# A decoder layer on one core: the first feature pair by eight plain block products, first norms tile by tile, no barrier, sooner merge weights, three operand sums on GpSimd

## The diff under test

Five things are changed. (1) `load_x` and the first norms go tile by tile: nine semaphores in place of three, the first tile's load ahead of the identity and the gain, a norm of one column for each tile, and a Sqrt at the start so that its table is there. (2) The barrier ahead of the prompt's attention is gone, and its semaphores are cleared inside `phase_attention`. (3) The merge weights are loaded behind the second block of cached keys in place of the fourth, and their splitting comes after more of the gated unit's own steps. (4) The first pair of features is computed by eight plain block products, as eight quarters of 258 tokens with 24 matmuls each, from the plain activation and weight blocks; the activation sums are first needed by the second pair, whose products come in another order. (5) Three of the eight activation sums, (4, 0), (2, 1) and (4, 1), go from VectorE to GpSimd.

```diff
@@ -507,19 +506,20 @@
             def bias_store(h):
                 sp.dma_start(g.d_bias[h, :].rearrange("(p m) -> p m", m=DIST), drow[:, h % 4, :]).then_inc(d_out, 16)
 
-            def load_x(q):
-                xv = g.x_prompt.rearrange("b (i p) d -> p (b i) d", p=P)
-                for i in range(*groups[q]):
-                    src = xv[:, i, :] if i < NT else g.x_sample.rearrange("b t d -> (b t) d")
-                    sp.dma_start(x_at[i], src).then_inc(x_in[q], 16)
-
+            def load_x(i):
+                src = g.x_prompt.rearrange("b (i p) d -> p (b i) d", p=P)[:, i, :] if i < NT else \
+                    g.x_sample.rearrange("b t d -> (b t) d")
+                sp.dma_start(x_at[i], src).then_inc(x_in[i], 16)
+
+            load_x(0)
+            sp.dma_start(g.ident[:, :], g.c_ident).then_inc(ident_in, 16)
             sp.dma_start(gain, g.g_pre_mix.partition_broadcast(P)).then_inc(gain_in, 16)
-            sp.dma_start(g.ident[:, :], g.c_ident).then_inc(ident_in, 16)
-            load_x(0)
             load_x(1)
+            load_x(2)
             load_w(0)
-            load_x(2)
             load_w(1)
+            for i in range(3, 9):
+                load_x(i)
             sp.dma_start(nci[:, :], g.c_not_causal).then_inc(nci_in, 16)
             for v in range(NU):
...
@@ -807,44 +807,44 @@
                 act.activation(xlt, ps[0:NG, 4, 0:P], ACT.Copy)
                 act.activation(x1t[:, :, :].rearrange("p t c -> p (t c)"), ps[:, 5, 0:2 * P], ACT.Copy).then_inc(last_copied, 1)
 
-            def squares(q):
-                first, last = groups[q]
-                act.wait_ge(x_in[q], 16 * (last - first))
-                for i in range(first, last):
-                    n = TILES[i][1]
-                    if i:
-                        act.wait_ge(ss_done, i)
-                    act.activation(junk[0:n, :], x_at[i], ACT.Square, accum_out=ss[0:n, i:i + 1]).then_inc(ss_done, 1)
-
-            def root(q):
-                first, last = groups[q]
-                act.wait_ge(var_done, q + 1)
-                act.activation(std[:, first:last], var[:, first:last], ACT.Sqrt).then_inc(std_done, 1)
+            def square_sum(i):
+                n = TILES[i][1]
+                act.wait_ge(x_in[i], 16)
+                act.wait_ge(ss_done, i) if i else act.wait_ge(ss_zero, 1)
+                act.activation(junk[0:n, :], x_at[i], ACT.Square, accum_out=ss[0:n, i:i + 1]).then_inc(ss_done, 1)
+
+            def root(i):
+                act.wait_ge(var_done, i + 1)
+                act.activation(std[:, i:i + 1], var[:, i:i + 1], ACT.Sqrt).then_inc(std_done, 1)
 
             def x_high(i):
                 t0, n = TILES[i]
...
@@ -1019,12 +1022,16 @@
                 dve.wait_ge(x_ready, b + 1)
                 step(dve.tensor_copy(x_last[:, b * GB:(b + 1) * GB].unsqueeze(2), xall[:, :, NC:NC + 1]))
 
-            def norms(q):
-                first, last = groups[q]
-                dve.wait_ge(ss_done, last)
-                dve.tensor_scalar(var[:, first:last], ss[:, first:last], 1.0 / D, EPS, ALU.mult, ALU.add).then_inc(var_done, 1)
-                dve.wait_ge(std_done, q + 1)
-                newton_rstd(dve, rstd[:, first:last], std[:, first:last], var[:, first:last], rstd_done, 5 * q)
+            def norm(i):
+                dve.wait_ge(ss_done, i + 1)
+                dve.tensor_scalar(var[:, i:i + 1], ss[:, i:i + 1], 1.0 / D, EPS, ALU.mult, ALU.add).then_inc(var_done, 1)
+                dve.wait_ge(std_done, i + 1)
+                newton_rstd(dve, rstd[:, i:i + 1], std[:, i:i + 1], var[:, i:i + 1], rstd_done, 5 * i)
+                if i >= 2:
+                    dve.wait_ge(h_turned, i - 1)
+                n = TILES[i][1]
+                dve.scalar_tensor_tensor(out=xn[i % 2][0:n, :], in0=x_at[i], scalar=rstd[0:n, i:i + 1],
+                                         in1=gain[0:n, :], op0=ALU.mult, op1=ALU.mult).then_inc(xn_done, 1)
 
             def x_low(i):
...
@@ -1319,7 +1327,7 @@
     return [bucket(max(n, 0)) for n in range(1024)]
 
 
-def phase_attention(nc, g):
+def phase_attention(nc, g, mix_sems):
 
     with ExitStack() as ctx:
         sb = lambda n, s, d=F32: ctx.enter_context(nc.sbuf_tensor("t_" + n, s, d))
@@ -1352,6 +1360,7 @@
             sem("ix_" + n) for n in ("qm_ready", "turned", "copied", "w", "read", "done", "ready", "summed",
                                      "taken", "step"))
         const_in = sem("const_in")
+        nc.clear_and_free_semaphores(mix_sems)
         block = ctx.enter_context(nc.Block())
         IX = 9
         ROUNDS = STOPK // 8
@@ -1762,7 +1771,7 @@
                 for q in range(2):
                     sp.dma_start(kk[:, b % 2, q, :], g.cache_k[bass.ds(pages[q], 1), :, :].rearrange(
                         "a p c -> p (a c)")).then_inc(k_in[b % 2], 16)
-                if b == 3:
+                if b == 1:
                     for m in range(2):
                         g.mw.load(sp, g, m)
             sp.dma_start(gs0[:, :], g.d_gates[:, 8, :]).then_inc(gs_in, 16)
@@ -1801,13 +1810,14 @@
             for b in range(4):
                 load_v(b)
             pool.memset(pT[:, :], 0.0).then_inc(zero, 1)
-            g.mw.low(pool, 0)
             pool.wait_ge(w_lo, 4)
             pool.wait_ge(msk_done, 1)
             y_low(0)
+            g.mw.low(pool, 0)
+            y_low(1)
             g.mw.low(pool, 1)
-            for m in range(1, 4):
-                y_low(m)
+            y_low(2)
+            y_low(3)
 
         @block.scalar
         def _(act):
@@ -1843,8 +1853,8 @@
                 sigmoid(t)
                 if t in (4, 7, 10):
                     y_high((t - 4) // 3)
-                if t in (2, 5):
-                    g.mw.high(act, (t - 2) // 3)
+                if t in (5, 8):
+                    g.mw.high(act, (t - 5) // 3)
             act.wait_ge(one_set, 1)
             act.activation(one[:, :], one[:, :], ACT.Exp)
...
@@ -2306,9 +2317,9 @@
     def rows(i):
         return tiles[i][1]
 
-    T_ORDER = [(1, 0), (3, 0), (2, 0), (1, 1), (3, 1), (2, 1), (4, 0), (4, 1)]
-    T_SPLIT = [(1, 0), (1, 1), (2, 0), (2, 1), (3, 0), (3, 1), (4, 0), (4, 1)]
-    T_HIGH = [(1, 0), (2, 0), (1, 1), (2, 1), (3, 0), (3, 1), (4, 0), (4, 1)]
+    T_SUM = [(1, 0), (3, 0), (2, 0), (1, 1), (3, 1)]
+    T_POOL = [(4, 0), (2, 1), (4, 1)]
+    T_SPLIT = [(1, 0), (3, 0), (3, 1), (2, 0), (1, 1), (2, 1), (4, 0), (4, 1)]
 
     up_v = g.w_up.rearrange("(k p) n -> p k n", p=P)
...
@@ -2360,9 +2382,12 @@
 
     def no_hi(j, o):
 
-        if isinstance(j, int) and j == 0:
-            return (1, 4, 5, 6, 7, 2, 3)[o]
-        return j * 7 + (o + 1)
+        return 4 + HIGH_1.index(o) + 1 if isinstance(j, int) and j == 1 else no_lo(j, o)
+
+    def quarter(r, s, i):
+
+        return ps[:, {(0, 0, 0): 0, (0, 1, 0): 1, (1, 0, 0): 6, (1, 1, 0): 7, (0, 0, 1): 4, (1, 0, 1): 5, (0, 1, 1): 0,
+                      (1, 1, 1): 1}[r, s, i], 0:HB]
 
     def after(j, n):
...
@@ -2456,26 +2481,49 @@
             for r in range(2):
                 pool.tensor_copy(keep[:, :, channel(j, r)], up[:, r, NP:NP + 10].unsqueeze(2)).then_inc(kept_cols, 1)
 
+        def turned_sum(n, i):
+            _, _, b21, b22 = B[i]
+            b11 = B[i][0]
+            out, a, b = {2: (b22, b22, b11), 4: (b21, b21, b22)}[n]
+            if T_POOL.index((n, i)):
+                pool.wait_ge(t_pool, T_POOL.index((n, i)))
+            pool.tensor_tensor(out, a, b, ALU.subtract).then_inc(t_pool, 1)
+
+        pool.wait_ge(t_sum, T_SUM.index((2, 0)) + 1)
+        turned_sum(4, 0)
         pool.wait_ge(xn_done, 9)
         pool.memset(up[:, :, 0:2], 0.0).then_inc(zero, 1)
-        with pool.Fori(0, NPAIR // 2) as j:
+        pool.wait_ge(t_sum, T_SUM.index((3, 1)) + 1)
+        turned_sum(2, 1)
+        turned_sum(4, 1)
+        pool.wait_ge(t_lo, 5)
+        pool.wait_ge(cp, 4)
+        pool.wait_ge(cadd, 3)
+        keep_cols(0)
+        keep_cols(1)
+        with pool.Fori(0, NPAIR // 2 - 1) as j:
             for e in range(2):
-                keep_cols(j * 2 + e)
+                keep_cols(j * 2 + (2 + e))
 
     def scalar(act):
         def high(j, o, e):
 
-            if o in (0, 5, 6):
+            if o in (0, 5, 6) or not after(j, 1):
...
@@ -2543,38 +2594,44 @@
                 high(j + 1, 6, 1 - e)
 
         def first_pair():
-
-            high(0, 1, 0)
+            def quarter_copy(r, s, i, n):
+                act.wait_ge(prod_done, n)
+                return act.activation(upv[r][:, i, s, :], quarter(r, s, i), ACT.Copy)
+
+            quarter_copy(0, 0, 0, 1).then_inc(cp, 1)
+            quarter_copy(0, 1, 0, 2).then_inc(cp, 1)
+            turned_high(1, 0)
+            act.wait_ge(lo_done, 9)
+            raw_x(8)
+            turned_high(3, 0)
+            quarter_copy(1, 0, 0, 3)
+            quarter_copy(1, 1, 0, 3).then_inc(cp, 1)
+            high(1, 1, 1)
+            turned_high(3, 1)
```

(235 more changed lines are left out.)

52 lines of the change are left out of this document (26 added, 26 removed).

## The computation

```python
h = rmsnorm(x, g_pre_mix)
q, k, v, q_idx, k_idx, w_idx, u, g_att, g_ssm = split(h @ w_in)
y_att = attend(q, k, v, q_idx, w_idx, k_idx)       # top-k sparse attention
y_ssm = ssm_branch(u, ...)                         # diagonal SSM, then a gated unit:
#   g = gelu(y);  y = g * sigmoid(g @ w_glu + b_glu)
merged = sigmoid(g_att) * (y_att @ w_att_out) + sigmoid(g_ssm) * (y_ssm @ w_ssm_out)
x = x + rmsnorm(merged @ w_o, g_post_mix)
up = rmsnorm(x, g_pre_ffn) @ w_up                  # 1024 -> 8192
a, b = split(causal_conv3(up) + conv_b)
x = x + rmsnorm((gelu(a) * b) @ w_down, g_post_ffn)
```

## Baseline

| What | us |
|---|---|
| Median of three runs | 2077.22 |
| Lowest and highest run | 2073.37, 2078.83 |
| The profiled execution's own time | 2071.99 |
| Span of its trace | 2070.2 |
| TensorE matmul busy | 1954.9 (94%) |
| VectorE busy | 1491.8 (72%) |
| ScalarE busy | 795.8 (38%) |
| GpSimd busy | 309.2 (15%) |

### Profiler output for the unedited kernel

One profiled execution on the slowest core, in us unless ns is written; L12 is line 12 of the kernel. 1 busy time (PEld: TensorE's weight loads), 2 busy tenths in 40 slices (PEclk: granted clock), 3 DMA queues, 4 the chain that ended last, 5 costly groups with the idle time before them and its releaser, 6 DMA issues.

```text
span 2070.2 us, 36053 instructions
## 1 busy us (share of the span) xinstructions
PE 1954.9 (94%) x13707; PEld 1819.8 (88%) x13707; DVE 1491.8 (72%) x2561; ACT 795.8 (38%) x1279; POOL 309.2 (15%) x327
## 2 busy tenths in 40 slices
PE   5999999999978978999799999999999999999998
PEld 4959888899955667987689999999999999999998
DVE  5789988899647764427887777777777766666667
ACT  4243333332245641125544454544444432112113
POOL 0234333221234351230000000000000000000000
PEclk9999999999989999999899999999999999999999
DMA  5112222233240035422232323232322242332222
GB/s 158 47 41 82 83 68 85 77 94 104 72 127 8 2 133 162 153 102 103 82 82 62 91 61 91 61 91 67 85 71 81 71 142 103 121 125 93 83 99 82
DMA packets 186489, 183.71 MB, mean 89 GB/s; under 512 B 30618, under 2 KB 151866, under 8 KB 186242
## 3 DMA queue, kind: packets, MB, share of 16 engines
q1 hardware_dynamic: 185738, 180.12, 28.4%
q0 software_dynamic: 640, 2.10, 0.3%
HBM read 136.41 MB, written 44.86 MB: 88 GB/s over the span
## 4 chain that ended last, share of the span: by engine, by line
PE 45%; DVE 9%; ACT 3%; issue 2%; DVEq 0%; ACTq 0%
PE ps L2926 22%; PE ps L59 21%; DVE f_acc L2704 2%; PE ps L2998 2%; DVE f_acc L2708 1%; ACT f_acc L2482 1%; ACT f_junk L2586 1%; DVE f_up L2719 1%; DVE f_z L2797 1%; DVE f_sums L2687 1%; DVE f_z L2801 1%; DVE f_sums L2685 1%; DVE f_wst L2690 1%; DVE f_x L2677 0%; ACT f_up L2523 0%
## 5 line engine op out<-in xcount | busy, mean ns | idle before, releaser
L2926 PE MATMUL ps<-g_xT_h,f_wh 128*128 128x258 f32 x1024 | 294.2, 287 | 18.3 <-DVE g_xT_l L2695 8.8
L2926 PE MATMUL ps<-g_xT_l,f_wh 128*128 128x258 f32 x1024 | 290.4, 284 | 0.0
L2926 PE MATMUL ps<-g_xT_h,f_wl 128*128 128x258 f32 x1024 | 289.9, 283 | 0.0
L1093 PE MATMUL ps<-g_hT_h,j_wh 128*128 128x344 f32 (+1 forms) x840 | 285.2, 340 | 0.0
L1093 PE MATMUL ps<-g_hT_h,j_wl 128*128 128x344 f32 (+1 forms) x840 | 268.9, 320 | 0.0
L1093 PE MATMUL ps<-g_hT_l,j_wh 128*128 128x344 f32 (+1 forms) x840 | 268.8, 320 | 0.0
L59 PE MATMUL ps<-f_gh,f_dwh 128*128 128x344 f32 x768 | 245.8, 320 | 1.6 <-DVE f_fT L2840 1.6
L59 PE MATMUL ps<-f_gl,f_dwh 128*128 128x344 f32 x768 | 245.4, 320 | 0.0
L59 PE MATMUL ps<-f_gh,f_dwl 128*128 128x344 f32 x768 | 245.1, 319 | 0.0
L2842 DVE TENSOR_TENSOR f_fT<-ps,f_fT 128x1032 f32<-128x1032 f32 x119 | 146.6, 1232 | 123.2 <-PE ps L59 123.2
L2926 PE MATMUL ps<-f_th,f_wh 128*128 128x258 f32 x768 | 217.8, 284 | 3.3 <-DVE f_wl L2699 2.4
(11 more groups left out here) (466 smaller groups left out, 4257.6 us busy)
## 6 DMA issues: line engine op xcount, KB each, us to landing
f_wst<-in_w_up SPq DMA_DIRECT2D x64, 512.0 KB, 5.7
j_wst<-in_w_in SPq DMA_DIRECT2D x34, 512.0 KB, 4.5
d_prod<-f_acc SPq DMA_DIRECT2D x32, 516.0 KB, 3.4
f_gst<-d_prod SPq DMA_DIRECT2D x32, 516.0 KB, 5.6
f_dwst<-in_w_down SPq DMA_DIRECT2D x32, 512.0 KB, 4.1
d_gates<-j_ring SPq DMA_DIRECT2D x16, 516.0 KB, 3.0
m_gt<-d_gates SPq DMA_DIRECT2D x15, 516.0 KB, 4.4
a_k<-in_cache_k SPq DMA_DIRECT2D x16, 256.0 KB, 2.9
```

The source lines that it names most:

```text
L1093: mm = pe.matmul(ps[0:n, t % 2, 0:CH], w[:, s, k, 0:n], x[:, k, c * CH:(c + 1) * CH], start=(k == 0 and q == 0), stop=(k == KD - 1 and q = ...
L2926: mm = pe.matmul(ps[:, b + c, 0:HB], w[:, o, ks], x_[:, k, :], start=(o in (0, 1, 5) and k == 0 and n == 0), stop=(k == 3 and n == 2), ski ...
```

## A guess before measuring

TensorE was taken as busy for most of the span, time moving only where it idles or runs at a low clock. Gains of 17, 8, 3 and 4 us sum to 32, taken as 30: 2047 us, range 2033 to 2063.

## On the chip

The kernel now needs 0.96% less time.

The changed kernel took 2056.43 us (median of four runs, 2054.01 to 2059.99) against 2077.26 us for the kernel before (2073.37 to 2078.83): a ratio of 0.9904, 95% interval 0.9884 to 0.9924, which is 20.8 us sooner, or 16 to 24 us by the interval. In a second measurement on another occasion it took 2053.5 us against 2071.69 us, a ratio of 0.9905 (0.9883 to 0.9928), 18.2 us sooner.

What follows compares the result with a forecast made beforehand.

Steps and rivals of the forecast that it cites:

- First feature pairs: First two feature pairs: plain blocks let TensorE run while VectorE makes the sums; 24 more matmuls cost 2.8 us; gain 17 us.
- The start: Kernel start: norms of single tiles begin some 5 us sooner, first product near 23 us instead of 32.40; gain 8 us.
- The barrier: Barrier ahead of the prompt's attention: TensorE's 6.5 us there should shrink by half, a gain of 3 us.
- The gated unit: Gated unit: 6.3 us, where ScalarE stood behind the late merge weights, shrinks by 4 us, merge loads competing with cached keys.
- The way to slower: VectorE and GpSimd delay each other, second pair waits for lows, only extra matmuls and norm steps remain: 2085 us; slower 0.03.

## Looking back

### Why the prediction was right, and which sizes were off

The direction and the cause were right: TensorE's idle places ahead of long runs of products got shorter, and 2056.43 us lies inside the range forecast, 2033 to 2063 us. The main cause of the outcome is two parts of about equal weight: merge weights that no longer hold up ScalarE in the gated unit, and a first feature pair that needs no sums. With the merge weights alone put back the changed kernel took 2062.64 us, and the gated unit and merge lost 6.6 us; with the old last stage alone put back it took 2062.7 us, and the up-projection lost 6.7 us. The changed kernel itself took 2056.43 and 2053.5 us. The sum of 32 us, taken as 30, was too high: the parts measured by the two traces add up to 15 us, half of it. They were sized wrongly in both directions, and that the time still fell into the range owes something to its width, which went down to a gain of 14 us. The medians differ by 20.8 us, 18.2 us in a second measurement; what they show beyond 15 us stands in no part, and the profiled execution before was 5 us faster than its kernel's median.

- **First feature pairs, forecast 17 us, measured 6.8 us.** This is the term that failed most. The forecast counted 26 us lost before, to waits and to the low clock, and left 6 us of waits after. By the traces TensorE waited 19.3 us before in the 95 us around the first pairs (8.8 us for an activation sum's low part, and the five below) and 10.4 us after (7.0 + 1.4 + 0.8 + 0.8 + 0.4). That is 8.9 us less; 24 more matmuls cost 2.8 us, which leaves 6.1 us. The rest is a little less time at the low clock, where 54 matmuls ran about 0.1 us longer each before and 48 after (an estimate from the distance of their starts in the timelines, 0.215 us against 0.12 us). So about 24 us were lost before and 15 us after: the 26 us were near, and the 6 us left too little to waits and nothing to the clock. The step that was missing is ScalarE's order: 7.0 of the 10.4 us are TensorE waiting for ScalarE to copy a product out of PSUM, with the gelu of the pair before ahead of the copy. I named VectorE as the engine that would be tight. With the second pair's copies alone moved ahead of the gelu the up-projection took 3.9 us less than in the changed kernel's trace, 3 to 4 us less than in five traces, so ScalarE's order held that much. In the third pair the same copy waits for the gelu too (TensorE stands 3.9 us), and ScalarE there waits 2.22 us for VectorE's convolution first; which of the two would have to move was not tried. Nor had the plain first pair, the second pair's order and the sums on GpSimd a run each.

```profile
PE ps L2926 <- DVE g_xT_l L2788: 4.1, 1, 4.1
PE ps L2926 <- DVE f_wl L2699: 2.4, 2, 2.1
PE ps L2926 <- issue: 1.7, 1, 1.7
PE ps L2926 <- ACT f_up L2523: 1.4, 1, 1.4
PE ps L2926 <- ACT f_up L2518: 0.9, 1, 0.9
```

- **The clock.** Each of the two long stops in these pairs, 3.09 and 3.87 us, is followed by matmuls at the lower of the two clock levels: behind the first, a mean of 0.66 from 1030 to 1040 us, where 6.91 us of busy time gave 36 matmuls and the full clock gives 86 in 10 us. With the first stop taken away the clock was 1.00 there, but behind the next stop it was 0.66 from 1050 to 1060 us, where the changed kernel had 0.98 and then 0.85. A stop taken away was thus worth more than its 3.1 us, but not the whole 5.7 us that it and the clock behind it had cost.
- **The start, forecast 8 us, measured 0.2 to 0.7 us.** The first product did come near the forecast, at 23.1 us instead of 32.4 us. The step that failed is that this lead would last. The first third of the tokens comes sooner, but ScalarE's copy of its first result stands behind the norms of later tiles, which go one behind the other through the small steps of VectorE and ScalarE. On the way to the last third TensorE waited 4.02 us for that copy and 1.73 us for a later tile, where the kernel before waited 0.92 us in all; this took 4.8 us of the 9.3 us, one more tile's transposes in the same stretch about 1 us, and the rest is not taken apart here. The last third began 0.7 us sooner in one pair of traces and, with the old start put back alone for comparison, 0.2 us sooner in another. With the four refining steps of each norm left out, the last third began 4.3 us sooner than in the changed kernel, 2.4 us of it gained behind the first product, so these steps do pace it.
- **The barrier, forecast 3 us, measured 1.4 us.** The forecast took half of TensorE's 6.5 us. From the last product of the first stage to the first of attention it took 8.6 us before and 7.2 to 7.3 us in all seven traces without the barrier; TensorE's wait went from 6.5 to 5.2 us. I put what is left down to a join of the engines at the edge of the two phases; that is not shown, and no run had this part alone.
- **The gated unit, forecast 4 us, measured 7.9 us, of which 1.3 us went back in the merge.** The mechanism was as forecast: ScalarE stood behind the late merge weights, for 11.58 us before and 11.64 us when only this part is put back, and TensorE's 6.3 us for a sigmoid went with it. The size was too low because I took the price from TensorE's one long wait and then took a third off for competition of the loads with the cached keys; the cached keys, now later, cost VectorE one wait of 4.06 us, which shows in no wait of TensorE in the gated unit. Beside the wait of 6.3 us the stretch won 1.6 us at the clock: TensorE was busy there for 33.37 us at a mean clock of 0.87 before and for 31.78 us at 0.93 after, with as many matmuls (the windows below, the first from the kernel before, the second from the changed kernel). The merge then waits 2.6 us for a low part on GpSimd; in a second trace of the changed kernel this wait is not there, and nothing is given back.

```profile
742.50:782.90 40.40, 33.37 (x163) 0.87 0.58 195
```

```profile
740.80:773.30 32.50, 31.78 (x163) 0.93 0.71 231
```

- **The way to slower**, VectorE and GpSimd delaying each other and the second pair waiting for its low parts, came about in small part: they do delay each other (below), for the most part while TensorE had the plain quarters to run, but the second pair's first product waited 1.4 us for a low part that was held up in this way.

### What to carry to other kernels

ScalarE worked its list in order in these traces: look for the item in it that waits for a load or for another engine, and count everything behind it as waiting too; here one load behind the wrong item cost ScalarE 11.64 us, and one gelu ahead of a copy cost TensorE 3.09 us and its clock. A lead at the first product of a stage is worth only what is left of it when the last part of the stage's operands comes in, so measure a new start at that landmark, 54 us here, and not at the first matmul. When work is added to fill a wait, add its own time to the sum and then ask which engine ends the next wait; here TensorE went from waiting for VectorE to waiting for ScalarE.

### What the runs showed of the hardware

GpSimd's new sums hold up VectorE. The timeline of the changed kernel (start and duration in us):

```profile
987.72 2.03 POOL L2490 TENSOR_TENSOR f_x<-f_x 128x1032 f32<-128x1032 f32 x1 [85.90 <-DVE f_x L2733]
...
987.97 0.17 DVE L74 RECIPROCAL f_st<-f_st 128x1 f32<-128x1 f32 x1 [0.27 <-ACT f_st L2645]
988.17 1.59 DVE L76 TENSOR_TENSOR f_st<-f_st 128x1 f32<-128x1 f32 x1
...
1014.69 4.20 DVE L2751 TENSOR_TENSOR f_tl<-f_x,f_th 128x1032 fp32r<-128x1032 f32 x2
1014.85 5.92 POOL L2490 TENSOR_TENSOR f_x<-f_x 128x1032 f32<-128x1032 f32 x2 [7.31 <-DVE f_x L2733]
...
1018.81 2.51 DVE L2755 TENSOR_TENSOR f_wl<-f_wst,f_wh 128x512 fp32r<-128x512 f32 x1
...
1021.47 0.36 PE L2983 MATMUL ps<-g_xT_h,f_wh 128*128 128x258 f32 x1 [1.42 <-DVE f_wl L2755]
```

A product of one column, 0.16 us elsewhere, takes 1.59 us and ends when GpSimd's sum ends (987.72 + 2.03 = 989.75; 988.17 + 1.59 = 989.76), while a reciprocal with one input runs its usual 0.17 us in between. Two low parts take 4.20 us instead of twice 1.22, and a weight's low part 2.51 us instead of 0.68. Together VectorE lost 1.43 + 1.76 + 1.83 = 5.0 us, more than the three sums of about 1.24 us that were taken from it (an estimate from these rows; the sums put back alone were not run). The same three operations are lengthened, to within 0.01 us, in all six traces with the sums on GpSimd; in the kernel before and with the old last stage put back, where GpSimd makes no such sums, none of their kind takes longer than 0.16, 1.23 and 0.69 us in this stretch. The Trainium skill's page "SBUF — State Buffer" (section "SBUF: two separate sides") says that VectorE with two SBUF inputs and GpSimd reading SBUF take one shared port pair in turn, the loser blocked for the whole instruction; these rows agree, the one-input reciprocal too. One of these delays reached TensorE: the weight's low part that took 1.83 us longer is the one for which the second pair's first product waited 1.42 us.

The first stage's own time was less steady than expected: 519.2 to 524.5 us in eight traces from the landmark near 54 us (the head of the last third of the tokens) to its last product. The two ends are traces of the same code for this stage, the kernel before (524.5 us) and the changed kernel with the old start put back (519.2 us). In the shorter one the granted clock was 1.00 in every window from 60 to 560 us; in the longer one it was 0.96 from 240 to 280 us, 0.99 from 280 to 320 us and 0.96 from 320 to 360 us. Of the 5.3 us the clock thus holds about 3.6 us (an estimate from these windows: 0.04 + 0.01 + 0.04 of 40 us each).
